# A decoder block on eight cores: the loads of x moved to ScalarE's queue, the first weight unit issued first

## What was changed

SyncE issues unit 0 first, then unit 1, the table, and the other units. ScalarE's queue takes g1 and behind it the two halves of x. The load `touched` is gone, and so is the wait for it. Of the six waking matmuls between the two halves' sums three stay there, and three run ahead of the first sum, behind a wait for x's first half. The readers of the table (VectorE's `inv_count`, ScalarE's first product) wait for it later in their order.

```diff
--- before.py
+++ after.py
@@ -89,7 +89,7 @@
 TAP_PAIRS = (TAPS + 1) // 2
 ACT_PART, PART = 6, 12
 POOL_TAPS = ((ACT_TAPS, ACT_TAPS + PART - ACT_PART, 2), (ACT_TAPS + PART - ACT_PART, TAPS - 1, 2), (TAPS - 1, TAPS, 1))
-WARM_UP = (9, 6, 4)
+WARM_UP = (9, 3, 4, 3)
 
 
 def hybrid_block(nc, x_t, table, pool_w, final_g, units, out):
@@ -167,7 +167,6 @@
         fin_rstd = sb("fin_rstd", [P, 1])
         y = sb("y", [P, D])
         fin_g = sb("fin_g", [P, D])
-        touched = sb("touched", [P, KT])
 
         bank = [ctx.enter_context(nc.psum_tensor(f"bank{n}", [P, BANK], F32)) for n in range(8)]
 
@@ -186,7 +185,6 @@
 
         x_loaded = [sem(f"x_loaded{h}") for h in range(2)]
         g1_loaded = sem("g1_loaded")
-        units_touched = sem("units_touched")
         table_loaded = sem("table_loaded")
         pool_w_loaded = sem("pool_w_loaded")
         final_g_loaded = sem("final_g_loaded")
@@ -321,11 +319,10 @@
         @block.sync
         def _(sp):
 
-            for h in range(2):
-                sp.dma_start(x[:, halves(h), :], x_t[:, halves(h), :]).then_inc(x_loaded[h], 16)
             sp.dma_start(ring[:, 0, :], units[0]).then_inc(unit_loaded[0], 16)
-            sp.dma_start(par[:, KT:TABLE], table[:, KT:TABLE]).then_inc(table_loaded, 16)
             for n in LOAD_ORDER:
+                if n == 2:
+                    sp.dma_start(par[:, KT:TABLE], table[:, KT:TABLE]).then_inc(table_loaded, 16)
                 if n == U_OUT_B:
                     sp.dma_start(pw[:, :, :], pool_w).then_inc(pool_w_loaded, 16)
                 if n >= RING:
@@ -338,7 +335,6 @@
                 first = BANK + h * HALF_BANK
                 sp.wait_ge(y1_ready, h + 1)
                 sp.dma_start(out[:, first:first + HALF_BANK], y[:, first:first + HALF_BANK]).then_inc(stored, 16)
-            sp.wait_ge(units_touched, 16)
             sp.wait_ge(stored, 3 * 16)
 
         @block.gpsimd
@@ -414,8 +410,9 @@
                 nc.scalar.activation(w_hi[:, s % SPLIT, :], ring[:, n % RING, :], ACT.Copy).then_inc(unit_hi, 1)
 
 
-            act.dma_start(touched[:, :], units[0, :, 0:KT]).then_inc(units_touched, 16)
             act.dma_start(par[:, 0:KT], table[:, 0:KT]).then_inc(g1_loaded, 16)
+            for h in range(2):
+                act.dma_start(x[:, halves(h), :], x_t[:, halves(h), :]).then_inc(x_loaded[h], 16)
             act.wait_ge(made, 1)
             load_functions(ACT.Sqrt)
             for h in range(2):
@@ -433,9 +430,9 @@
                                      ACT.Copy).then_inc(b_copied, 1)
 
 
-            act.wait_ge(table_loaded, 16)
             act.wait_ge(gate0_scaled, 1)
             nc.scalar.activation(sig[:, 0, :], gate0[:, :], ACT.Sigmoid).then_inc(sig_done, 1)
+            act.wait_ge(table_loaded, 16)
             for j in range(CT):
                 act.wait_ge(u_done, j + 1)
                 if j >= 2:
@@ -574,10 +571,6 @@
                 nc.vector.tensor_tensor(xn[:, halves(h), :], xg[:, halves(h), :],
                                         rstd1[:, :].unsqueeze(1).broadcast_to([P, half, NX]),
                                         ALU.mult).then_inc(xn_ready, 1)
-            dve.wait_ge(table_loaded, 16)
-            dve.wait_ge(made, MADE)
-            nc.vector.reciprocal(inv_count[:, :, 0:EDGE], col("counts", 0, CT * EDGE).rearrange(
-                "p (g e) -> p g e", g=CT)).then_inc(count_made, 1)
 
 
             dve.wait_ge(gate_proj, 1)
@@ -588,6 +581,10 @@
             dve.wait_ge(u0_done, 1)
             dve.wait_ge(value_proj, 1)
             nc.vector.tensor_tensor(u[:, 0, :], bank[VALUE_BANK[0]][:, 0:NX], u0[:, :], ALU.mult).then_inc(u_done, 1)
+            dve.wait_ge(table_loaded, 16)
+            dve.wait_ge(made, MADE)
+            nc.vector.reciprocal(inv_count[:, :, 0:EDGE], col("counts", 0, CT * EDGE).rearrange(
+                "p (g e) -> p g e", g=CT)).then_inc(count_made, 1)
 
             def gated(j):
 
@@ -804,6 +801,8 @@
                     nc.tensor.matmul(bank[WARM_BANK][:, 0:P], waking[:, :], waking[:, :], start=True, stop=True)
 
             warm_up(WARM_UP[0])
+            pe.wait_ge(x_loaded[0], 16)
+            warm_up(WARM_UP[3])
 
             pe.wait_ge(made, 2)
             for k in range(half):
```

## What the kernel has to compute

```python
h = rmsnorm(x, norm_mix_g)
a_val, a_gate, b_in = split(h @ w_in)            # 512 channels each
ya = silu(layernorm(causal_dwconv31(a_val * sigmoid(a_gate))))
yb = (trailing means over 2, 4, 8, 16 tokens minus the token, by group) @ pool_w * pool_scale
x = x + concat(ya, yb) @ w_out
h = rmsnorm(x, norm_ffn_g)
gate, val = split(h @ w_up)                      # 2816 channels each
x = x + (silu(causal_dwconv3(gate)) * val) @ w_down
return rmsnorm(x, norm_final_g)
```

## Baseline

| what | value |
|---|---|
| median of 3 runs | 166.78 us (166.75 to 187.81) |
| profiled execution: its time / span of its slowest core | 167.18 us / 165.4 us |
| span of the 8 cores | 162.1 to 165.4 us |
| granted TensorE clock, mean of a core | 0.980 (core 3, the slowest) to 1.000 (core 5, the fastest) |
| PE busy / DVE / ACT / POOL, core 3 | 156.4 / 122.7 / 99.4 / 25.1 us |
| chain that ended last: PE / DMA | 90% / 6% |
| the DMA piece of that chain | unit 0, 1.64 to 11.20 us |
| DMA moved | 47.41 MB, 287 GB/s in the mean |

### Its profile

How to read it: one execution, slowest core, us unless ns; L and a number is a source line. 1 busy time by engine, 2 the same in 40 slices (tenths; PEclk the granted TensorE clock), 3 DMA queues, 4 the chain that set the end, 5 groups by cost and what they waited for, 6 DMA issues and landing times.

```text
span 165.4 us, 3026 instructions; the slowest of 8 cores (162.1 to 165.4 us)
## 1 busy us (share of the span) xinstructions
PE 156.4 (95%) x1158; PEld 148.7 (90%) x1158; DVE 122.7 (74%) x176; ACT 99.4 (60%) x177; POOL 25.1 (15%) x38
## 2 busy tenths in 40 slices
PE   7949999999999999999999999999999999999970
PEld 7949999997999999989898999989899999989840
DVE  0581289998718497978888896978887897876872
ACT  4240698995496885729283737557283646855541
POOL 3000698898500000000000000000000000000000
PEclk9996999999999999999999999999999999999996
DMA  5999999999999999999999999999999999700003
GB/s 149 245 283 311 333 344 337 309 335 353 321 315 345 337 321 355 331 357 327 347 325 309 361 341 331 331 351 341 321 331 345 337 337 325 268 33 0 0 0 127
DMA packets 7645, 47.41 MB, mean 287 GB/s; under 512 B 1104, under 2 KB 1488, under 8 KB 2128
## 3 DMA queue, kind: packets, MB, share of 16 engines
q1 hardware_dynamic: 7200, 46.95, 85.8%
q10 hardware_dynamic: 432, 0.27, 0.5%
HBM read 46.70 MB, written 0.52 MB: 286 GB/s over the span
## 4 chain that ended last, share of the span: by engine, by line
PE 90%; DMA 6%; ACT 1%; SPq 0%; issue 0%; DVE 0%; DVEq 0%; ACTq 0%
PE bank L927 36%; PE bank L921 24%; PE bank L824 16%; PE bank L866 9%; DMA ring<-units 6%; PE bank L984 2%; PE bank L953 1%; PE bank L856 1%; PE bank L1008 1%; PE bank L860 0%; SPq L325 0%; ACT xn L544 0%; DVE y L790 0%; DVEq L96 0%; ACT fin_std L548 0%
## 5 line engine op out<-in xcount | busy, mean ns | idle before, releaser
L662 DVE TENSOR_TENSOR w_lo<-ring,w_hi 128x2048 fp32r<-128x2048 f32 x18 | 41.0, 2291 | 2.9 <-ACT w_hi L414 2.8
L414 ACT ACTIVATE w_hi<-ring 128x2048 fp32r<-128x2048 f32 x22 | 41.7, 1901 | 0.0
L921 PE MATMUL bank<-xg,ring 128*128 128x130 f32 x352 | 41.1, 275 | 0.0
L921 PEld LDWEIGHTS bank<-xg,ring 128*128 128x128 f32 x352 | 40.3, 191 | 0.1
L525 ACT ACTIVATE taps<-gate,par 128x128 f32<-128x128 f32 x22 | 9.7, 487 | 25.5 <-DVE gate L737 25.5
L927 PE MATMUL bank<-w_hi,x_hi 128*128 128x256 f32 x88 | 24.9, 283 | 0.0
L927 PE MATMUL bank<-w_hi,x_lo 128*128 128x256 f32 x88 | 24.6, 280 | 0.0
L927 PE MATMUL bank<-w_lo,x_hi 128*128 128x256 f32 x88 | 24.6, 279 | 0.0
L824 PE MATMUL bank<-xn,ring 128*128 128x160 f32 (+3 forms) x160 | 21.0, 292 | 0.0
L824 PEld LDWEIGHTS bank<-xn,ring 128*128 128x128 f32 x160 | 20.8, 190 | 0.0
L370 POOL TENSOR_TENSOR prod<-u,par 128x780 f32<-128x780 f32 (+2 forms) x12 | 16.7, 1422 | 17.2 <-DVE u L590 15.8
(11 more groups left out here) (100 smaller groups left out, 176.7 us busy)
## 6 DMA issues: line engine op xcount, KB each, us to landing
ring<-units SPq DMA_DIRECT2D x43, 1024.0 KB, 22.6
x<-x_t SPq DMA_DIRECT2D x2, 320.0 KB, 3.8
fin_g<-final_g SPq DMA_DIRECT2D x1, 512.0 KB, 19.9
pw<-pool_w SPq DMA_DIRECT2D x1, 256.0 KB, 22.6
out<-y SPq DMA_DIRECT2D x2, 128.0 KB, 2.4
out<-y ACTq DMA_DIRECT2D x1, 256.0 KB, 2.4
par<-table SPq DMA_DIRECT2D x1, 155.0 KB, 9.5
touched<-units ACTq DMA_DIRECT2D x1, 4.0 KB, 3.1
```

The costliest lines, as they stand in the source:

```text
L414: nc.scalar.activation(w_hi[:, s % SPLIT, :], ring[:, n % RING, :], ACT.Copy).then_inc(unit_hi, 1)
L662: nc.vector.tensor_tensor(w_lo[:, s % SPLIT, :], ring[:, n % RING, :], w_hi[:, s % SPLIT, :].bitcast(F32), ALU.subtract).then_inc(value_lo ...
L921: mm = nc.tensor.matmul(pair_of(FGATE_BANK[i % 2], N1)[:, t, :], w[:, t, k, :], x1g[:, k, :], start=k == 0, stop=k == KT - 1)
```

## On the chip

The edit cost 4.4% of the run time.

The kernel became slower: 173.85 us, the median of six runs, a ratio of 1.0444 to the kernel before (95% interval 1.0415 to 1.0472). Ratios here compare undisturbed runs alone, since in some runs several cores get a lower granted clock (here one of the six, 197.51 us, at 0.80 to 0.84 on four cores). The profiled execution took 174.04 us, its slowest core (core 0) 172.2 us; the other cores' spans are 170.6 to 171.9 us, and no core was spared. From slowest core to slowest core the span grew by 6.8 us (165.4 to 172.2).

The account below looks back on a forecast made before the run. TensorE bounds the kernel from unit 0's first product: start at 14.6 us plus 152.4 to 154.2 us gives a span of 167.0 to 168.8 us; with 1.4 us more, 168.4 to 170.2 us. Predicted 169.2 us, range 163.3 to 171.3 us.

Parts of the forecast that it names:

- the start of the first product sets the end: TensorE hardly pauses from unit 0's first product on; 154.2 us remain behind it on core 3, 152.4 us on core 0.
- first products that run slowly: Core 3's first 32 products took 6.29 us against 4.61 us on core 0; some core may still run them slowly.
- x would take turns with the units: Two queues alternate packet by packet whatever the size: g1 lands with unit 0, x's halves with unit 1 and the table.
- the time at which x's second half lands: 2.9 MB stand before x's second half on the DMA engines; put at 11.5 us, where it was 5.9 us.
- an allowance for larger packets: First three slices moved 2.8 MB in 12.4 us; with larger packets 11.5 us was taken for the 2.9 MB.
- The time from x's second half to the product: Core 3 takes 3.15 us from x's second half to the last waking matmuls' end, putting the product at 14.6 us.
- DMA would give nothing back: DMA, busy to the 35th slice, gains slack from a later start and gives nothing back.
- The prediction's way to a faster kernel: Queues share by bytes or x comes early: first product near 9.5 us, full clock, about 163.4 us; over 2% faster: 0.13.

## Afterwards

### Why the prediction was right in its mechanism and wrong in its size

The main cause: x's two halves, put on ScalarE's queue, take turns on the DMA engines with SyncE's transfers of 1 MB, so x's second half came into use at 14.09 to 16.23 us over the cores in place of 5.35 to 6.95 us, and the first product of unit 0, which sets the offset of all that follows, started at 18.21 to 19.89 us in place of 9.71 to 11.24 us. With x's loads alone put back on SyncE's queue ahead of unit 0, and the rest of the change kept, the kernel took 166.75 us, 0.9983 of before (0.994 to 1.0027).

- That the start of the first product sets the end was right. On the slowest core (core 0) 152.3 us followed it after the change, 152.4 us on the same core before. The prediction allowed 1.8 us for first products that run slowly, as on core 3 before (6.29 us for 32 of them); they did not, and took 4.51 us on every core.
- That x would take turns with the units was right. The prediction read it from one detail of the profile before: a load of 4 KB on the second queue (g1, the second there) came into use just after x's second half (the second on SyncE's queue), on both cores looked at. After the change x's second half came into use 0.14 to 0.23 us after the table's landing on all eight cores, each third on its queue. With x's loads issued ahead of g1's, g1's 4 KB landed 0.2 us after the table instead. With SyncE made to issue nothing behind unit 0 until x was in, x was in by 9.4 to 10.8 us over the cores and the kernel took 169.82 us. The Trainium skill, "DMA: Bandwidth & Descriptors", section "Queues, rings and completion order", says that every DMA engine goes round the queues that have work, a packet at a time; the trace agrees, with the 0.14 to 0.23 us. A turn was one row here: on core 0 each of g1's 128 rows of 32 bytes was followed by a row of SyncE's queue within 5 ns.
- The step that failed is the time at which x's second half lands. The prediction had 2.9 MB stand before it, and from the bytes that the first three slices moved before the change, with an allowance for larger packets, put it at 11.5 us. It was 16.2 us on the slowest core, 4.7 us later, and this has two parts. The rate was taken too high, by some 2.1 us: 215 GB/s over the first 13.78 us make 2.96 MB, so the 2.9 MB alone needed some 13.6 us. The allowance for larger packets is not borne out, as the same core moved 220 GB/s over its first 13.78 us before the change. The other part, some 2.6 us, is that x is in only when the last of its shares is, and the sum took all shares to be done when the bytes were. The sixteen counts of x's second half came from 13.44 to 16.21 us on this core, the first at about the time by which 2.9 MB had passed. When the last came, 234 GB/s x 16.22 us = 3.8 MB had passed, 0.9 MB more than stood up to it. The profile before had the same gap in plain sight: unit 0 was awaited until 11.20 us, when 216 GB/s x 11.20 us = 2.4 MB had passed, of which only 1.7 MB (x, unit 0, and two loads of 4 KB) stood up to its end. These are the stretches, of core 0 after and core 3 before (the last figure is GB/s):

```profile
0.00:13.78 13.78, 4.21 (x18) 3.92 (x18) 0.17 (x1) 1.49 (x2) 1.55 (x13) 0.83 0.80 215
0.00:16.22 16.22, 6.62 (x28) 6.32 (x29) 1.39 (x3) 2.22 (x3) 1.55 (x13) 0.78 0.83 234
...
0.00:11.20 11.20, 7.91 (x46) 7.44 (x46) 5.14 (x8) 4.84 (x7) 1.54 (x13) 1.00 0.82 216
```

- The Trainium skill, "DMA: Bandwidth & Descriptors", section "Why a DMA increments its semaphore by 16 and not by 1", says that a transfer is spread over up to 16 engines which finish independently, and that only the full count means landed. The trace agrees, with the 2.8 us between the first and the last count of x's second half. Why some engines lag, and why all cores start slowly, stays open.
- The time from x's second half to the product, 3.15 us in the prediction, was 3.66 us on the slowest core and 2.85 to 4.73 us over the cores. It is longest where x came earliest, 14.09 us on core 2. There the granted clock was 0.50 from 14 to 18 us, the 1.2 GHz level, after TensorE had stood idle for 7.41 us, and its own chain of waking passes and sums, begun with x's first half, was the later of the two. On cores 1 and 4, where the granted clock stayed at 1.00 in these 4 us, it was 2.85 and 3.27 us. On the slowest core 16.2 us for x, 3.7 us to the product and 152.3 us behind it make the span of 172.2 us, and the run takes 1.7 us more (173.85 - 172.2).
- That DMA would give nothing back held on the slowest core, as the 152.3 us say, but not on all. On cores 2 and 4 before, TensorE waited 0.5 and 0.8 us for weights after its first 32 products, and on no core after the change; what follows the first product went from 153.8 and 154.1 us there to 152.5 and 152.4 us. Neither core sets the time after the change.
- The prediction's way to a faster kernel had x and unit 0 both there by some 8 us and the first product near 9.5 us. Even with nothing issued behind unit 0, x was in at 9.4 us at the earliest. By the 3.15 us that the prediction counts from x to the product, x would have had to be in by 6.4 us for that product.

### What to carry to other kernels

A second queue is not a fast lane: here it shared the DMA engines with the first by turns of one row, so that a small load on it landed with the load that had the same place on the other queue. What matters first must stand first on both. In a start that has several loads in flight, read when a load lands from a load that landed: compare the bytes moved by then with those that stood up to its end (here 2.4 against 1.7 MB), and do not go by a mean rate. Relieving the load that is awaited last is worth only what the next one leaves: here unit 0's wait of 2.17 us at most, against some 10 us by which x was put back.

### What the runs showed of the hardware that was not expected

A load of 4 KB took 13.4 us from issue to landing when it was third on its queue, and 3.6 us as the first on its queue with x first on the other. The sixteen shares of one load landed up to 3.8 us apart (x's second half on core 1 after the change, from 12.31 to 16.15 us).

Loading the first two units as four transfers of 2 KB rows each made SyncE's issue of one transfer of unit 1 take 1.36 us on the slowest core, longer than that of a whole unit with the change as it was (0.80 us on its slowest core). The slowest core then moved 170 GB/s over its first 12.30 us, where the same core moved 208 GB/s with whole units.

And the start itself was slow with almost nothing queued: 1.7 MB needed some 10 us on the core shown, where from the fourth slice on the kernel moves 318 to 354 GB/s. In the kernel after the change, 14 of the 22 rows of 8 KB that began between 5 and 6 us on core 0 took over 1 us, where the median of the later ones is 0.31 us. Why is open.

With SyncE held back until x was in, TensorE's three waking passes after 4.32 us of idling took 1.65 us. With x on SyncE's queue three such passes without that pause took 0.83 us. The granted clock was 1.00 both times.
